# Block two's recurrence as four streams over quarters of the tokens, and attention's values with the attention weights as the moving operand

**Profile.** How to read it: one execution, slowest core, us unless ns; L and a number is a source line. 1 busy time by engine, 2 the same in 40 slices (tenths; PEclk the granted TensorE clock), 3 DMA queues, 4 the chain that set the end, 5 groups by cost and what they waited for, 6 DMA issues and landing times.

```text
span 3458.7 us, 55898 instructions
## 1 busy us (share of the span) xinstructions
PE 3282.1 (95%) x24008; PEld 2729.2 (79%) x24008; DVE 1732.3 (50%) x3048; ACT 1221.7 (35%) x2193; POOL 76.4 (2%) x124
## 2 busy tenths in 40 slices
PE   6899999989999999999899998889899999999998
PEld 5788877779888888888777776777677788888887
DVE  8457353345674243346765545454545653433355
ACT  5233454442543221224443222444434431212133
POOL 0000000001000000000000000000000000000000
PEclk9899999999999999999999999999999999999999
DMA  2111122224322111123443122000002231111123
GB/s 103 65 60 62 65 87 77 74 99 131 132 98 86 55 37 55 40 71 130 144 166 127 70 74 84 11 29 29 11 20 98 86 99 54 48 51 47 52 97 110
DMA packets 85238, 262.34 MB, mean 76 GB/s; under 512 B 10208, under 2 KB 10336, under 8 KB 84864
## 3 DMA queue, kind: packets, MB, share of 16 engines
q1 hardware_dynamic: 73056, 217.78, 18.7%
q0 software_dynamic: 7040, 23.16, 1.9%
q10 hardware_dynamic: 4896, 17.84, 1.3%
HBM read 216.51 MB, written 42.21 MB: 75 GB/s over the span
## 4 chain that ended last, share of the span: by engine, by line
PE 79%; DVE 12%; ACT 6%; issue 2%; DMA 1%; DVEq 0%; SPq 0%; ACTq 0%
PE ps L127 76%; PE ps L126 2%; DVE HB L166 2%; PE ps L135 1%; DVE w_lo L166 1%; ACT L145 1%; ACT w_hi L163 1%; DVE HB L176 1%; ACT m_D L145 1%; DVE r_t L166 1%; DVE C L176 0%; DVE r_in L166 0%; DVE m_SS L176 0%; DVE r_Xa L166 0%; DVE a_A L180 0%
## 5 line engine op out<-in xcount | busy, mean ns | idle before, releaser
L166 DVE TENSOR_TENSOR w_lo<-w_raw,w_hi 128x1024 fp32r<-128x1024 f32 (+3 forms) x353 | 393.6, 1115 | 373.1 <-ACT w_hi L163 371.0
L127 PE MATMUL ps<-XHA,w_hi 128*128 128x264 f32 (+3 forms) x1456 | 467.8, 321 | 36.1 <-DVE w_lo L166 31.8
L163 ACT ACTIVATE w_hi<-w_raw 128x1024 fp32r<-128x1024 f32 (+3 forms) x353 | 339.6, 962 | 337.9 <-PE ps L127 281.3
L127 PE MATMUL ps<-XLA,w_hi 128*128 128x264 f32 (+3 forms) x1456 | 458.0, 315 | 0.0
L127 PE MATMUL ps<-XHA,w_lo 128*128 128x264 f32 (+3 forms) x1456 | 456.5, 314 | 0.0
L127 PE MATMUL ps<-XHB,w_hi 128*128 128x512 f32 x920 | 375.5, 408 | 7.0 <-DVE w_lo L166 4.3
L127 PE MATMUL ps<-XLB,w_hi 128*128 128x512 f32 x920 | 360.6, 392 | 0.0
L127 PE MATMUL ps<-XHB,w_lo 128*128 128x512 f32 x920 | 360.5, 392 | 0.0
L127 PEld LDWEIGHTS ps<-XHA,w_hi 128*128 128x128 f32 x1456 | 276.6, 190 | 66.5 <-issue 41.4
L127 PEld LDWEIGHTS ps<-XLA,w_hi 128*128 128x128 f32 x1456 | 276.4, 190 | 21.2 <-issue 3.6
L127 PEld LDWEIGHTS ps<-XHA,w_lo 128*128 128x128 f32 x1456 | 276.9, 190 | 16.4
(11 more groups left out here) (441 smaller groups left out, 6136.0 us busy)
## 6 DMA issues: line engine op xcount, KB each, us to landing
w_raw<-in_f_gate SPq DMA_DIRECT2D x66, 512.0 KB, 3.2
w_raw<-in_f_up SPq DMA_DIRECT2D x66, 512.0 KB, 3.2
w_raw<-in_w_out SPq DMA_DIRECT2D x32, 512.0 KB, 3.3
w_raw<-in_f_down SPq DMA_DIRECT2D x48, 320.0 KB, 2.9
w_raw<-in_f_down SPq DMA_DIRECT2D x32, 384.0 KB, 3.1
w_raw<-in_w_rkv SPq DMA_DIRECT2D x24, 512.0 KB, 3.3
w_raw<-in_w_attn SPq DMA_DIRECT2D x24, 512.0 KB, 3.9
w_raw<-in_w_qkvo SPq DMA_DIRECT2D x16, 512.0 KB, 3.2
```

What stands on the lines that cost most here:

```text
L127: return Issued(e.matmul(out, a, b, start=start, stop=stop))
L163: return Issued(self.eng and self.eng.activation(out, src, ACT.Copy))
L166: return Issued(self.eng and self.eng.tensor_tensor(out, a, b, op))
```

**Timings so far.**

| what | value |
|---|---|
| median of three runs | 3462.05 us |
| profiled execution, span | 3458.7 us |
| TensorE busy (PE) | 3282.1 us, 95% |
| VectorE busy (DVE) | 1732.3 us, 50% |
| ScalarE busy (ACT) | 1221.7 us, 35% |
| TensorE's share of the chain that ended last | 79% |
| DMA, mean | 76 GB/s |

**Task.**

```
p = x_normed @ w_in;  r, k, v, wd, ad, gd = split(shift_mix(p_rwkv))
w_log = -softplus(-(w0 + tanh(wd) @ w_up)) - 0.5;  decay = exp(-exp(w_log))
a = sigmoid(a0 + ad @ a_up);  g = sigmoid(gd) @ g_up
kk = normalise(k * k_k);  k = k * (1 + (a - 1) * k_a)
state = state * decay + (state @ -kk) (kk * a)^T + v k^T ;  y = state @ r      # per token and head
y = (groupnorm(y) * ln_w + ln_b + sum(r * k * r_k) * v) * g
s = q k^T / 8, three dilation patterns merged = one mask of log counts
o = rmsnorm(softmax(s) v) * attn_g                                              # per head of 64
x = x + concat(y, o) @ w_out
```

**Patch.** The recurrence becomes four streams, one for each head pair j, each working through four quarters of 256 tokens (4 chunks of 64), with one PSUM bank per stream and starts 9 steps apart. All recurrence entries of `WARM` go. The sigmoids are computed as exponentials and logarithms; the decay factors to the end of a chunk are applied to the state (`pc`) and no longer to the operands; X and its transpose lie side by side and are updated together; the group norm's mean is taken by a product with a centring matrix. `BESIDE` goes from 0.41 to 0.2.

In attention, the values become the loaded operand and the transposed weights the moving one, both heads of a pair into the two halves of the partitions of one bank; the output is then in the layout that the rest wants. The norm's sum of squares is taken by TensorE. The values' input gets a tile of its own (`aV`), loaded ahead of the queries and keys.

```diff
-LAG, K0, RS, RM, NG, PRE, MID, POST, HN, Q1, Q2, Q3, Q4, Q5 = 20, 1, 3, 5, 4, 42, 18, 8, 8, 1, 1, 1, 1, 1
-BESIDE, BEG, ATT = 0.41, 6, 2
+LAG, K0, RS, RM, NG, PRE, MID, POST, HN, Q5 = 9, 1, 3, 5, 4, 42, 18, 8, 8, 1
+BESIDE, BEG, ATT = 0.2, 6, 2
@@ WARM
-    (0, "bon", 1): 3, (0, "bon", 2): 7, (0, "bon", 3): 2, (0, "tA", 2): 2, (0, "tA", 3): 1, (0, ("Y", 0), 0): 10,
-    (0, ("Y", 0), 1): 3, (0, ("Y", 0), 2): 4, (0, "S", 1, 4): 1, (1, ("Y", 0), 0): 4, (1, ("Y", 0), 3): 1,
-    (1, "S", 2, 0): 3, (1, "WU", 3, 0): 2, (0, ("Y", 3), 2): 3, (0, ("Y", 2), 3): 3, (0, ("Y", 4), 3): 2, (1, ("Y", 4), 3): 4,
@@ in3_act, behind the two activations of the projection
+            A.table(LN_EXP)
@@ rwkv_pe
-    for u, (j, hf) in enumerate(halves(g)):
+    for u in QUARTERS:
...
         for lv in range(5):
-            if lv and (g, ("Y", lv), u) in WARM:
-                P.warm(K.atb.take(P, ("warm", g, lv, u)), K, (g, ("Y", lv), u))
-                P.wait_ge(S.dve, ("Xt", u, lv))
-            products(("Y", lv), lambda h, c: [(x.GB[heads(h), c, 0, :], x.X[heads(h), block(c)])], S.dve, ("Xt", u, lv))
+            b = D.ps.take(P, (("Y", lv), u))
+            P.wait_ge(S.dve, ("Xt", u, lv))
+            products(("Y", lv), b, lambda h, c: [(x.GB[heads(h), c, 0, :], x.X[heads(h), block(c)])])
             yield
+            b = D.ps.take(P, ("Xt", u, lv))
             P.wait_ge(S.dve, ("Y", u, lv))
             if lv < 4:
-                bx = D.ps.take(P, ("X", u, lv))
-            by = D.ps.take(P, ("Xt", u, lv))
-            for c in range(8):
+                products(("X", lv), low(b), lambda h, c: [(x.Xt[heads(h), block(c)], x.Y[heads(h), block(c)])])
+            products(("Xt", lv), high(b), lambda h, c: [(x.Y[heads(h), block(c)], x.Xt[heads(h), block(c)])])
+            yield
...
+        for c in range(4):
+            if u < 3 or c < 3:
+                b, first = D.ps.take(P, ("S", u, c)), u == 0 and c == 0
                 for h in range(2):
+                    P.mm(b[heads(h), 0:64], x.Kt[heads(h), block(c)], x.Vt[heads(h), block(c)], True, False)
+                    op = P.mm(b[heads(h), 0:64], x.Bt[heads(h), block(c)], x.WU[heads(h), c, 1, :], False, first)
+                if not first:
+                    P.wait_ge(S.dve, ("F", u))
+                    P.wait_ge(S.dve, ("S", 4 * u + c))
+                    for h in range(2):
+                        op = P.mm(b[heads(h), 0:64], x.FT[heads(h), block(c)], x.state(u, c)[heads(h), :], False, True)
+                op.then_inc(S.pe, ("S", u, c))
+            yield
@@ attention_pe
-        def values(u):
-            i, h = UNITS[u]
-            b = ps.take(P, ("w", j, u))
-            PT = K.aPT[u % 2]
-            P.wait_ge(S.act, ("p", j, u))
+        def values(i):
+            b = ps.take(P, ("w", j, i))
+            P.wait_ge(S.act, ("p", j, 2 * i + 1))
             P.wait_ge(S.act, ("VT", j))
             for c in range(i + 1):
-                op = P.mm(b[:, 0:64], PT[:, 128 * c:128 * c + 128], K.aVT[:, 128 * c + 64 * h:128 * c + 64 * h + 64], c == 0,
-                          c == i)
-            op.then_inc(S.pe, ("w", j, u))
+                for h in range(2):
+                    op = P.mm(b[heads(h), 0:128], K.aVT[:, 128 * c + 64 * h:128 * c + 64 * h + 64],
+                              K.aPT[h][:, 128 * c:128 * c + 128], c == 0, c == i)
+            op.then_inc(S.pe, ("w", j, i))
+
+        def squares(n):
+            b = ps.take(P, ("q", j, n))
+            P.wait_ge(S.act, ("sq", j, n))
+            P.wait_ge(S.dve, ("den", j, n))
+            P.mm(b[:, 0:512], K.ones64, K.asq[:, :], True, False, True)
+            for i in range(4):
+                for h in range(2):
+                    at = 8 * n + 2 * i + h
+                    op = P.mm(b[heads(h), 128 * i:128 * i + 128], K.aden2[:, at:at + 1].broadcast_to([128, 64]), K.ident, False,
+                              i == 3, True)
+            op.then_inc(S.pe, ("q", j, n))
...
-        yield from pause(2 + Q5)
-        for c in (0, 4):
-            b = ps.take(P, ("y", j, c))
-            if c == 0:
-                P.warm(b, K, f"y{j}")
-                P.wait_ge(S.dve, ("norm", j))
-            for n in range(4):
-                op = P.tp(b[:, 128 * n:128 * n + 128], K.HB[:, 4 + j, 128 * (c + n):128 * (c + n) + 128], K.ident)
-            op.then_inc(S.pe, ("y", j, c))
+        yield
+        yield
+        squares(1)
+        yield
+        yield from pause(Q5)
         yield
@@ attention_act
-            A.cp(HO[:, i, h, :], ps["w", j, u][:, 0:64]).then_inc(a)
-            if u:
-                A.after(a)
-            A.act(K.asq[:, :], ps["w", j, u][:, 0:64], ACT.Square, acc=K.ass[:, 2 * i + h:2 * i + h + 1]).then_inc(a, ("o", j, u))
+            A.cp(K.HB[:, 4 + j, 128 * i:128 * i + 128], ps["w", j, i][:, 0:128]).then_inc(a, ("o", j, i))
...
@@ attention_load
+    if j:
+        D.wait_ge(S.pe, ("v", j - 1, 4))
+    D.dma(K.aV[:, :], K.attn[8 + j]).then_inc(K.a_v, ("in", j), by=16)
+    if j:
+        D.wait_ge(S.pe, ("s", j - 1, 15, 512))
     D.dma(K.aq[:, :], K.attn[j]).then_inc(K.a_ld, by=16)
-    D.dma(K.ak[:, :], K.attn[4 + j]).then_inc(K.a_ld, by=16)
-    if j:
-        D.wait_ge(S.pe, ("t", j - 1, 15))
-    D.dma(K.aA[(18 * j) % 2][:, :], K.attn[8 + j]).then_inc(K.a_ld, ("in", j), by=16)
+    D.dma(K.ak[:, :], K.attn[4 + j]).then_inc(K.a_ld, ("in", j), by=16)
@@ braid
-    late, step = streams[1], 0
+    begin, step = {s: LAG * n for n, s in enumerate(streams)}, 0
     while streams:
+        for s in list(streams):
+            if step >= begin.get(s, 0) and next(s, END) == END:
+                streams.remove(s)
         step += 1
-        for s in list(streams):
-            if s is late and step < LAG:
-                continue
-            if next(s, END) == END:
-                streams.remove(s)
         yield
```

More of the change, by code:

```diff
@@ L2218, in in3_dve @@
             rows, at = (64, 12) if name == "wa2" else (96, 13)
-            for row in (0, 2, 4, 7):
+            for row in (0, 3):
                 V.wait_ge(K.hs[row], ("h2", c))
@@ L2250, in in3_sp @@
         D.dma(dst[:, 512 * c:512 * c + 512], spills3(K, c)[n % 4]).then_inc(K.pst[n % 4], ("out", n), by=16)
-def halves(g):
-    return [(2 * g, 0), (2 * g + 1, 0), (2 * g + 1, 1), (2 * g, 1)]
+STREAMS = (0, 1, 2, 3)
+QUARTERS = (0, 1, 2, 3)
+DECAY = 0.6065306597126334
 def first_half_over(L, K):
@@ L2282, in by64, with low, high @@
     return a.rearrange("p (c x) -> p c x", x=64)
-class Half:
+def low(b):
+    return b[:, 0:256]
+def high(b):
+    return b[:, 256:512]
+class Quarter:
     def __init__(self, D):
         S = D.S
[L2290 to L2302, removed]
@@ new lines, in __init__, with state @@
+        self.AR, self.AM, self.GB, self.GK, self.WU = [pairs(n) for n in ("AR", "AM", "GB", "GK", "BK")]
+        self.be, self.ka = low(S["BK"]), high(S["BK"])
+        self.k2, self.e3 = self.a, self.lw
+        self.Vt, self.Bt, self.Kt = self.k, self.kk, self.cum
+        self.X, self.Xt, self.Y = D.four[:, 0, :], self.r, self.lw
+        self.FT, self.Rh = self.X, self.lw
+        self.yy, self.sq, self.rs = self.kk, self.bn, self.cum
+    def state(self, u, c):
+        return self.slots[(4 * u + c) % 5]
@@ L2307, in half_over, with quarter_over, tokens, rwkv_pe @@
+def quarter_over(L, S, u, own):
     if u:
-        for sig in (S.pe, S.act, S.dve, S.pool):
+        for sig in (S.pe, S.act, S.dve):
             if sig is not own:
                 L.wait_ge(sig, ("end", u - 1))
-def rwkv_pe(P, K, g):
-    D, S = K.rw[g], K.rws[g]
-    x = Half(D)
+def tokens(K, u, rows):
+    return lora_place(K, u // 2, rows)[:, 256 * (u % 2):256 * (u % 2) + 256]
+def rwkv_pe(P, K, j):
+    D, S = K.rw[j], K.rws[j]
+    x = Quarter(D)
     yield from pause(BEG)
     P.wait_ge(K.in3.act, ("aqkv", 0, 11))
-    for u, (j, hf) in enumerate(halves(g)):
[L2319 to L2343, removed]
-            P.wait_ge(sig, event)
-            for c in range(8):
[L2346 to L2379, removed]
@@ L2380, in products, with dense64 @@
+    for u in QUARTERS:
+        def dense64(name, b, lhs, src, sig, event):
+            P.wait_ge(sig, event)
+            P.mm(b, lhs, src, True, True).then_inc(S.pe, (name, u))
+        def products(name, b, factors):
+            for c in range(4):
                 for h in range(2):
@@ L2384, in products, with wide @@
             op.then_inc(S.pe, (name, u))
-        products("L", lambda h, c: [(x.AR[heads(h), c, 0, :], x.be[heads(h), block(c)])])
+        def wide(name, lhs, rhs):
+            b = D.ps.take(P, (name, u))
+            for c in range(4):
+                for h in range(2):
+                    op = P.mm(b[heads(h), 128 * c:128 * c + 128], lhs[heads(h), block(c)],
+                              rhs[heads(h), c, :, :].rearrange("p a x -> p (a x)"), True, True)
+            op.then_inc(S.pe, (name, u))
@@ new lines, in turn @@
+        def turn(name, b, src):
```

(279 more changed lines are left out.)

392 lines of the change are left out of this document (134 added, 258 removed).

**Forecast.** TensorE was taken as the bound between 1880 and 2640 us, so time could come only from its work or its 70 us idle. -28 -34 +10 -12 +15 +15 = -34 us gave 3428 us, eight in ten between 3385 and 3462.

**After the run.** New time over old: 0.9714, so faster.

| | us | of the kernel before, 95% interval |
|---|---|---|
| before, median of 4 | 3462.3 (3459.5 to 3464.9) | 1 |
| after, median of 4 | 3362.4 (3360.0 to 3367.5) | 0.9714 [0.9702, 0.9725] |

What follows compares the result with a forecast made beforehand.

Steps and rivals of the forecast that it cites:

- The step that failed: idle: Shared stretch of recurrence and attention: TensorE's 70 us of idle changes by -12, +15 and +15 us, together +18 us.
- What the warming products filled turns partly into waiting: Recurrence: four streams leave more between a chain's steps, but time the warming products filled becomes partly waiting, +15 us.
- The squares on ScalarE no longer hold back the scores: Attention: ScalarE's squares, which held back the scores for 12.3 us, go, -12 us.
- Attention's last quarter alone: After recurrence ends some 30 steps ahead, attention's last quarter runs alone, waiting on ScalarE's exponentials, +15 us.
- the bad case: Shared stretch: without warming products the granted clock falls from 0.96 to about 0.88, +40 us; slower overall had chance 0.12.
- TensorE's work: Between 1880 and 2640 us: values -28, warming products -34, new squares less output transposes +10, together -52 us.
- The values: Attention: the two heads' products overlap in column halves, so values fall from 73.8 to about 46 us, -28 us.
- The warming products: Recurrence: the hand-placed warming products, 34.0 us, go almost wholly, -34 us.
- The squares less the output transposes: Attention on TensorE: new products for the sum of squares, less the removed output transposes, +10 us.
- All other recurrence products keep their columns: Recurrence on TensorE: the products not otherwise named stream as many columns as before; no time was booked.
- The way to the other side: Shared stretch: no column-half overlap, clock about 0.88 (+40), lone attention tail twice as long (+15), about 3485 us; slower 0.12.

**Why the prediction was right in its direction and wrong in its size.**

The forecast was 3428 us, -34 us, within 3385 to 3462; the kernel takes 3362, -100 us.

**The main cause.** The recurrence's steps depend on each other through VectorE and ScalarE, and each engine works its list in order. With four short streams instead of two long ones, the work of three other streams and of attention lies between two steps of a chain, and TensorE hardly waits for them: idle between 1866 us and the end of the heads fell from 70.0 to 37.4 us, even though the products that had filled waits were taken out. The same kernel with the streams' steps taken two at a time in pairs, with every operation kept, took 3470.9 us, 108 us more, with 104.7 us of idle; with attention's step between the two it took 3406.3 us, with 68.6 us of idle. So the spacing is shown to be what keeps the waits away, and with its loss the whole gain goes. That the step from two long streams to four short ones acts through this spacing and nothing else is argued from there; no kernel with two streams and all else new was run.

**How the gain adds up.** Taking the warming products out of the kernel before costs 19 us (3483.1 against 3463.7 in the same set of runs); the four-stream recurrence with the old attention brings 76 us (3407.2); the new attention brings 45 us (3362.4). The 76 us hold everything that came with the streams: the fewer steps slipped into the projection and the cheaper ScalarE work were not tried apart, and how much each brings stays open. One number bears on the first: beside the projection idle fell from 12.2 to 0.3 us, but with the steps in pairs and as few of them slipped in it was 14.4 us, so fewer slipped-in steps do not remove idle by themselves. The fused update of X and its transpose brings nothing: undone alone, 3360.6 us.

**The step that failed: idle.** It was put at +18 us, in three terms. *What the warming products filled turns partly into waiting, +15 us*: the wrong sign. In the old order it would have been right and even too small (without the warming products alone idle rose by 26.6 us), but the same sentence of the forecast named the four streams as what leaves more between two steps, and then gave that no value. *The squares on ScalarE no longer hold back the scores, -12 us*: the wait moved. The scores now wait 14.6 us on ScalarE's copies of the transposed weights. *Attention's last quarter alone, +15 us*: right; the last 53.1 us hold 15.0 us of TensorE idle. Without this end and without the scores' waits on ScalarE, idle fell from 57.7 to 11.2 us: where the first term had +15, the runs have -46. The three came to -32.6 us instead of +18: 51 of the 63 us by which the change in this stretch was missed (-96.9 against -34).

**The granted clock.** The forecast let it stand at 0.96, and saw it move only in the bad case, where it fell. It is 1.00. Up to the last step of the recurrence (1866 to 2483.5 us in the kernel after; in the kernels with two streams, where both end together, the whole stretch) the kernels order themselves by idle:

| kernel | TensorE idle, us | granted clock | time, us |
|---|---|---|---|
| after | 22.4 | 1.00 | 3362.4 |
| four streams, old attention | 27.8 | 0.99 | 3407.2 |
| attention's step between the two of a pair | 54.5 | 0.99 | 3406.3 |
| before | 70.0 | 0.97 | 3462.3 |
| streams' steps in pairs | 89.7 | 0.96 | 3470.9 |
| before without warming products | 96.6 | 0.93 | 3483.1 |

Where the clock falls, the products around the waits become longer too: without the warming products, 37.4 us of work went and busy time fell by 7.6 us only. The Trainium skill, TensorE: Matmul & The Clock Gate, Part 1, describes this gate: an array that is kept busy gets 2.4 GHz, and idle stretches bring it back to 1.2. By that rule, the traces agree in direction up to the end of the recurrence: 0.97 to 0.93 as idle went from 70.0 to 96.6 us. Behind it they do not. Where attention works alone, 16.5 us of idle in 76.4 us went with 0.66 in its old form, and 15.0 us in 53.1 us with 0.98 in its new one; and in the old form the clock stood at 0.50 for 28 us in which TensorE worked 25.2 us. So idle does not set the clock by itself, attention's new form is what held it at the end, and why it does so is open.

**TensorE's work: nearly right.** -52 us were forecast, -64.3 measured. The values were put at -28 us by an overlap of two heads in the two halves of the columns; they went from 73.8 to 38.6 us, -35. With the heads one after the other they cost 58.0 us, so the overlap is real (19 us), and so is a part that the forecast did not have, the cheaper shape (58.0 against 73.8 us). The Trainium skill, TensorE: Matmul & The Clock Gate, Part 3, on the packing of small products, says that products whose outputs start on different partitions occupy different columns and run side by side; 38.6 against 58.0 us agrees with it. The warming products were put at -34 us: their own time fell by 38.1 us, but that is no gain by itself: taken out alone, they made the kernel slower. The squares less the output transposes were put at +10: 8.8 + 8.7 - 4.4 = +13.1 us.

**"All other recurrence products keep their columns": true, but not their price.** The dense ones (those not made of 64x64 pieces) went from 512 to 256 columns each. Their groups' busy times summed to 60.7 us before (26.0, 15.5, 10.5, 8.7) and 76.4 us after (22.2, 21.2, 11.1, 11.0, 10.9) for as many columns, at a higher clock. A group's busy time runs over gaps that other groups fill and can mislead, but the starts agree for the group that reads `r_wl`: at a clock of 1.00, four instructions of 512 columns took 1.97 us to the start of the next product before, and four of 256 columns take 1.38 us after, where half would be 0.99. Before, then after:

```profile
2240.52 2.04 PE L127 MATMUL ps<-HB,r_wl 32*128 32x512 f32 x4
2242.49 1.09 PE L127 MATMUL ps<-r_AM,r_in 64*64 64x128 f32 x16
```

```profile
2397.17 1.45 PE L127 MATMUL ps<-HB,r_wl 32*128 32x256 f32 x4
2398.55 0.34 PE L127 MATMUL ps<-r_in,r_kc 64*64 64x64 f32 x4
```

**The way to the other side** was that the column halves do not overlap, the clock falls to 0.88 and attention's lone end is twice as long, for 3485 us. Its own terms give more: 3428 + 28 + 40 + 15 = 3511 us. The halves overlap, and the lone end held the 15 us of idle of the forecast. A fall of the clock was a real danger: it came, to 0.91 in the shared part, where the warming products were taken out and nothing put in their place.

**What to carry to other kernels.**

In a braid of dependent chains with a fixed order on every engine, count what lies between two steps of one chain: it should outlast the product, what lies ahead in the other engine's queue, and that engine's operation. With four half-sized streams the order alone was worth 108 us here. Filler products are a substitute for that spacing: judge them together with the waits and the clock that they hold up, and take them out only along with what caused the waits. And when a wait on one buffer goes, look for the next reader of the same ring of PSUM banks before booking it as a gain.

**What the runs showed of the hardware that was not expected.**

- Taking out products that compute nothing made the kernel slower: 1.0053 [1.0038, 1.0068], with the granted clock from 0.97 to 0.93 over 786.5 us. They took 37.4 us, but without them the other products took an estimated 30 us more (689.9 - 660.1) and idle grew by 26.6 us.
- The order of the products of two accumulations that share quarters of the array does not matter: alternating or one after the other, 30 and 29 ns from start to start. For products that share all rows and differ only in the columns it does: 38.6 us alternating, 58.0 us head by head.
- With TensorE at work for 25.2 of 28 us, the granted clock stood at 0.50 (four streams with the old attention, where attention works alone: values of 64 columns behind a full weight load, transposes, scores). With attention's new form alone it was 0.98, though TensorE then worked only 38.1 of 53.1 us.
- Cutting products of 512 streamed columns into 256 each made the dense groups 1.26 times dearer (60.7 to 76.4 us of the groups' busy time), though at a higher clock.
